# First products of a two-layer backbone: condition blocks loaded in pairs, h made pair by pair, w_in ahead of the second group's x

**Profile.** How to read it: one execution, slowest core, us unless ns; L and a number is a source line. 1 busy time by engine, 2 the same in 40 slices (tenths; PEclk the granted TensorE clock), 3 DMA queues, 4 the chain that set the end, 5 groups by cost and what they waited for, 6 DMA issues and landing times.

```text
span 1177.1 us, 27424 instructions; the slowest of 8 cores (1168.1 to 1177.1 us)
## 1 busy us (share of the span) xinstructions
PE 1092.7 (93%) x8486; PEld 533.6 (45%) x8595; DVE 791.0 (67%) x1409; ACT 554.6 (47%) x768; POOL 414.5 (35%) x512
## 2 busy tenths in 40 slices
PE   3599899899999977999999999999999999999996
PEld 1344445444444456444444444444444444444442
DVE  0314658554446435777878888888888888888864
ACT  2222232332331145256565665656666666566673
POOL 1203346431554210143443343333333333333332
PEclk9799989999999988999999999999999999999998
DMA  8899554559886986533644453444534525434232
GB/s 277 226 174 304 134 152 118 148 182 284 283 242 116 198 207 236 174 76 80 138 99 98 84 138 87 115 106 96 136 77 115 124 70 133 105 97 107 48 75 72
DMA packets 193371, 168.71 MB, mean 143 GB/s; under 512 B 137936, under 2 KB 172112, under 8 KB 187472
## 3 DMA queue, kind: packets, MB, share of 16 engines
q1 hardware_dynamic: 182000, 147.00, 46.9%
q0 software_dynamic: 2016, 11.57, 6.2%
q10 hardware_dynamic: 9216, 8.39, 2.2%
HBM read 112.36 MB, written 33.36 MB: 124 GB/s over the span
## 4 chain that ended last, share of the span: by engine, by line
PE 77%; DMA 8%; issue 5%; DVE 4%; SPq 2%; POOL 2%; ACT 1%; ACTq 0%; DVEq 0%; POOLq 0%; another core or an unknown queue 0%
PE p L840 23%; PE p L587 10%; PE p L899 9%; PE p L830 8%; PE p L859 7%; PE p L579 7%; PE p L879 7%; DMA s_adab<-ada_b 2%; DMA xb_scratch<-s_xbo 2%; DMA s_XR<-xb_scratch 2%; PE p L550 1%; SPq L1548 1%; DMA yT_scratch<-s_ya 1%; PE p L772 1%; DMA s_hTl<-s_xnl 1%
## 5 line engine op out<-in xcount | busy, mean ns | idle before, releaser
L1041 ACT ACTIVATE s_PT<-p 128x1024 bf16<-128x1024 f32 x316 | 308.1, 1020 | 123.6 <-PE p L859 123.4
L840 PE MATMUL p<-s_winc,s_hTl 128*128 128x512 bf16 x1244 | 285.6, 379 | 5.7 <-issue 4.4
L840 PEld LDWEIGHTS p<-s_winc,s_hTl 128*128 128x128 bf16 x1280 | 117.6, 98 | 167.0 <-issue 38.1
L587 PE MATMUL p<-s_hT,s_win 128*128 128x512 bf16 x751 | 173.6, 381 | 4.0 <-DVE s_vh L1097 2.8
L1482 POOL TENSOR_TENSOR s_og<-s_on,s_sgl 128x512 bf16<-128x512 f32 x64 | 95.5, 1492 | 101.9 <-DVE s_on L1337 101.0
L1316 DVE TENSOR_TENSOR s_PT<-s_PT,s_maskb 128x1024 bf16<-128x1024 bf16 x124 | 102.2, 824 | 30.8 <-ACT s_PT L1041 30.6
L1471 POOL TENSOR_TENSOR s_qr<-s_ra,s_rb 128x512 bf16<-128x512 f32 x64 | 90.3, 1412 | 91.8 <-DVE s_rb L1302 91.6
L579 PE MATMUL p<-s_win,s_hT 128*128 128x512 bf16 x496 | 117.4, 385 | 4.8 <-DVE s_hT L1082 2.0
L587 PEld LDWEIGHTS p<-s_hT,s_win 128*128 128x128 bf16 x768 | 74.2, 98 | 93.0 <-issue 11.1
L830 PE MATMUL p<-s_wout,s_yTg 128*128 128x512 bf16 x477 | 112.2, 380 | 1.5 <-DMA s_yTg<-s_syb 1.2
L899 PE MATMUL p<-s_wo,s_ogT 128*128 128x512 bf16 x466 | 107.8, 383 | 2.5 <-DMA s_ogT<-s_og 0.6
(11 more groups left out here) (164 smaller groups left out, 1548.2 us busy)
## 6 DMA issues: line engine op xcount, KB each, us to landing
s_xt<-x SPq DMA_DIRECT2D x32, 512.0 KB, 7.7
s_x1t<-x SPq DMA_DIRECT2D x32, 512.0 KB, 4.1
out<-s_x1t SPq DMA_DIRECT2D x32, 512.0 KB, 3.3
s_awst<-ada_w SPq DMA_DIRECT2D x12, 1024.0 KB, 11.7
s_awstl<-ada_w SPq DMA_DIRECT2D x12, 1024.0 KB, 8.7
s_yTg<-yT_scratch SPq DMA_DIRECT2D x13, 512.0 KB, 4.6
s_win<-w_in_ab POOLq DMA_DIRECT2D x5, 1024.0 KB, 17.5
s_winc<-w_in_c POOLq DMA_DIRECT2D x5, 1024.0 KB, 13.0
```

The costliest lines, as they stand in the source:

```text
L587: i = e.matmul(out=P.f[z][:, 0:nt], lhsT=win[:, blk, k, c * 128:(c + 1) * 128], rhs=h[:, k, :], start=k == 0, stop=k == 7)
L840: i = e.matmul(out=P.f[z][:], lhsT=hT1[k % 2][:, kk, :], rhs=winc[:, blk, kk, :], start=kk == 0, stop=kk == 7)
L1041: e.activation(out=PT[i % NP][:], in_=ap(P.f[z], 0, [[1, 1024]]), func=AF.Exp, scale=0.125).then_inc(P.free[z], 1)
```

**Timings so far.**

- time, median of 3 runs: 1200.89 us (1183.47 to 1201.02)
- time of the profiled execution: 1179.16 us
- its span, slowest core (all cores): 1177.1 us (1168.1 to 1177.1)
- granted TensorE clock, mean of each core: 0.979 to 0.985
- TensorE busy: 1092.7 us (93%)
- VectorE, ScalarE, GpSimd busy: 791.0, 554.6, 414.5 us
- chain that ended last: TensorE, DMA, issue, VectorE: 77%, 8%, 5%, 4%

**Task.**

```python
def adaln(cond, w, b):
    m = jax.nn.silu(cond) @ w + b
    return jnp.split(m, 3, axis=-1)

shift, scale, gate = adaln(c[:, None, :], ada_w[layer], ada_b[layer])
shift_c, scale_c, gate_c = adaln(c_ctx, ada_w[layer], ada_b[layer])
h = rms_norm(x, norm_g[layer]) * (1.0 + scale) + shift
# even layer, mixer_ab(h, w_in, ...):
z = h @ w_in                     # 1024 -> 2560
u, v, g_a, x_b, g_b = jnp.split(z, [A_W, 2 * A_W, 3 * A_W, 3 * A_W + B_W], axis=-1)
v = layer_norm(v, v_g)           # then a 128x128 product over the tokens of each chunk
y_a = u * sv * jax.nn.silu(g_a)
f = jnp.real(jnp.fft.fft2(x_b, axes=(1, 3), norm='ortho'))
y_b = f * jax.nn.silu(g_b)
x = x + gate * (jnp.concatenate([y_a, y_b], axis=-1) @ w_out)
# odd layer: windowed attention with a gate, then rms_norm(x, final_g)
```

**Change tried.** The condition blocks are loaded and multiplied in the order 0, 4, 1, 5, 2, 6, 3, 7, so that a shift block and its scale block come together; after each such pair modT and AB are made for its two channel chunks of 128 (a channel pair). The first group's transposes stand behind the second of these pairs. h of the first group is written one channel pair at a time, on VectorE (pairs 1 and 3) and ScalarE (pairs 0 and 2). The first four xb products are summed in four banks at once, channel pair by channel pair, two of the pairs ahead of block 7 and two behind it. In S1 they now come after only two of the second group's norms. The xb block of w_in is issued as soon as the fourth condition block has landed, the second block of w_in when x tile 5 has landed, ahead of the factors of tiles 4 to 7. Three small loads (ident, sel, ng) move from SyncE's queue to ScalarE's. The wait for the zeroed bias tiles moves behind the first weight block's issue. The functions turn_0 and xb_pair and modT_pair are new.

```diff
@@ -332,7 +332,7 @@
     awst_, scd_ = (awst0, awst1), (scd0, scd1)
 
 
-    ADA1 = (8, 9, 10, 11, 0, 1, 2, 3, 4, 5, 6, 7)
+    ADA0, ADA1 = (0, 4, 1, 5, 2, 6, 3, 7, 8, 9, 10, 11), (8, 9, 10, 11, 0, 1, 2, 3, 4, 5, 6, 7)
 
     def steps_1():
 
@@ -360,10 +360,9 @@
                 part2 += [("wt", i - 4)] + ([("wlt", i - 2)] if i < 10 else [])
         part3 = [("modT", (1, 7)), ("ar", (1, 0)), ("ar", (1, 1)), ("wcl", 2)]
         part4 = [("dturn", 0), ("dturn", 1), ("dkv", 0), ("dkv", 1), ("dkT", 0), ("dkT", 1)]
-        main = [("norm", 4)]
-        for j in range(5, 8):
-            main += [("norm", j), ("nx", j - 1)]
-        main += [("nx", 7)] + [("turn", (1, h)) for h in range(4)] + [("xb", j) for j in range(8)]
+        main = [("norm", 4), ("norm", 5), ("nx", 4)] + [("xb", j) for j in range(4)]
+        main += [("norm", 6), ("nx", 5), ("norm", 7), ("nx", 6), ("nx", 7)]
+        main += [("turn", (1, h)) for h in range(4)] + [("xb", j) for j in range(4, 8)]
         main += [("gb", (m, j)) for m in range(2) for j in range(4)] + [("swT", 0)]
         for m in range(2):
             for j in range(4):
@@ -492,7 +491,7 @@
 
     def slot_of(l, cb):
 
-        return cb if l == 0 else 12 + ADA1.index(cb)
+        return ADA0.index(cb) if l == 0 else 12 + ADA1.index(cb)
 
     def stage_of(l, cb):
 
@@ -602,18 +601,55 @@
 
 
         e.wait_ge(*C.at("ident", 0))
-        ring[0] = 0
-        for cb in range(8):
-            if cb == 6:
-                e.wait_ge(*C.at("identB", 0))
+        def modT_pair(p):
+            z, n = P.take(("modT", 0, p), 2)
+            e.wait_ge(P.free[z], n)
+            e.wait_ge(*C.at("sell", 1))
+            for cb in (p, p + 4):
+                e.wait_ge(*P.emptied(("ada", 0, cb)))
+                for ch in (2 * cb, 2 * cb + 1):
+                    i = e.matmul(out=P.f[z][:, 2 * ch:2 * ch + 2], lhsT=mod0[:, ch * 128:(ch + 1) * 128], rhs=sel[:, 256:258],
+                                 start=True, stop=True)
+            i.then_inc(P.full[z], 1)
+
+        def turn_0(kp):
+            turn_pair(("turn", 0, kp), 4, xn, (2 * kp, 2 * kp + 1), 512, (1, 3))
+
+        def xb_pair(kp):
+            if kp == 0:
+                weights(3)
                 for j in range(4):
-                    e.wait_ge(*C.at("xn", j))
-                for kp in range(4):
-                    turn_pair(("turn", 0, kp), 4, xn, (2 * kp, 2 * kp + 1), 512, (4, 5, 6, 7))
-            ada(0, cb, (0, 1))
-            if cb > 0:
-                modT_of(0, mod0, (cb - 1,), 2)
-        modT_of(0, mod0, (7,), 2)
+                    z, n = P.take(("xb", j), 4 + j)
+                    e.wait_ge(P.free[z], n)
+            e.wait_ge(*P.emptied(("turn", 0, kp)))
+            for j in range(4):
+                for kk in (2 * kp, 2 * kp + 1):
+                    i = e.matmul(out=P.f[4 + j][:], lhsT=hT[0][:, kk, j * 128:(j + 1) * 128], rhs=win[:, 3, kk, :],
+                                 start=kk == 0, stop=kk == 7)
+                if kp == 3:
+                    i.then_inc(P.full[4 + j], 1)
+
+        for p in range(2):
+            ada(0, p, (0,))
+            ada(0, p + 4, (0,))
+            modT_pair(p)
+        e.wait_ge(*C.at("identB", 0))
+        for j in range(4):
+            e.wait_ge(*C.at("xn", j))
+        turn_0(0)
+        turn_0(1)
+        ada(0, 2, (0,))
+        ada(0, 6, (0,))
+        modT_pair(2)
+        turn_0(2)
+        turn_0(3)
+        ada(0, 3, (0,))
+        xb_pair(0)
+        xb_pair(1)
+        ada(0, 7, (0,))
+        modT_pair(3)
+        xb_pair(2)
+        xb_pair(3)
         ring[:] = [0, 0, 0]
 
 
@@ -633,13 +669,11 @@
                     for j in range(4):
                         e.wait_ge(*C.at("xn", 4 * m + j))
                 turn_pair((w,) + k, 4, xn, (2 * kp, 2 * kp + 1), 512)
-            elif w == "xb":
+            elif w == "xb" and k >= 4:
                 m, j = k // 4, k % 4
                 if j == 0:
                     for kp in range(4):
                         e.wait_ge(*(C.at("hTm", (m, kp)) if m >= 3 else P.emptied(("turn", m, kp))))
-                if k == 0:
-                    weights(3)
                 proj((w, k), hT[m % 2], win, 3, j * 128)
             elif w == "v":
                 if k == 0:
@@ -907,13 +941,16 @@
             e.wait_ge(*P.filled(key))
             e.activation(out=dst[:, 0:nt], in_=P.f[z][:, 0:nt], func=AF.Silu).then_inc(P.free[z], 1)
 
+        e.dma_start(out=identF[:], in_=d_ident.ap()).then_inc(*C.landed("ident", 0, 0))
+        e.dma_start(out=sel[:], in_=d_sel.ap()).then_inc(*C.landed("sell", 0, 0))
+        e.dma_start(out=ng[:], in_=d_ng.ap()).then_inc(*C.landed("sell", 1, 0))
         e.wait_ge(*C.at("ccl", 0))
         e.activation(out=sc[:], in_=cc[:], func=AF.Silu).then_inc(*C.done("sc", 0))
         for w, k in S1:
             if (w, k) == ("norm", 4):
-                for kp in (2, 3):
+                for kp in (0, 2):
                     z, n = P.of(("turn", 0, kp))
-                    e.wait_ge(*C.at("mods", (0, 0)))
+                    e.wait_ge(*C.at("mods", (0, kp)))
                     e.wait_ge(*P.filled(("turn", 0, kp)))
                     for i, kk in enumerate((2 * kp, 2 * kp + 1)):
                         o = e.activation(out=hT[0][:, kk, :], in_=P.b[z][:, i * 512:(i + 1) * 512], func=AF.Identity,
@@ -945,7 +982,7 @@
                 if i >= 2:
                     e.wait_ge(*P.emptied(u_key(i - 2)))
                 else:
-                    e.wait_ge(*P.filled(("modT", 0)))
+                    e.wait_ge(*P.filled(("modT", 0, 3)))
                 silu((w,) + k if w == "ga" else (w, k), sga[i % 2], 512 if w == "ga" else 256)
             elif w in ("gx", "gc"):
                 l, cb = k
...
@@ -1102,14 +1139,35 @@
         e.wait_ge(*C.at("sc", 0))
         scd_of(0)
         e.wait_ge(*C.at("zero", 0))
-        for cb in range(8):
+        def modT_pair(p):
+            z, n = P.of(("modT", 0, p))
+            e.wait_ge(*P.filled(("modT", 0, p)))
+            e.tensor_copy(out=ap(modT[0], 2 * p, [[16, 2], [8, 2], [1, 2]]), in_=ap(P.f[z], 4 * p, [[1, 2], [16, 2], [2, 2]])
+                          ).then_inc(P.free[z], 1)
+            e.wait_ge(*P.emptied(("modT", 0, p)))
+            e.wait_ge(*C.at("sell", 1))
+            two = [[16, 2], [1, 2]]
+            e.scalar_tensor_tensor(out=ap(AB[0], 2 * p, two), in0=ap(modT[0], 8 + 2 * p, two), scalar=1.0, in1=ap(ng, 2 * p, [[0, 2], [1, 2]]),
+                                   op0=ALU.add, op1=ALU.mult)
+            e.tensor_copy(out=ap(AB[0], 8 + 2 * p, two), in_=ap(modT[0], 2 * p, two)).then_inc(*C.done("mods", (0, p)))
+
+        def ada_0(cb):
             ada(0, cb, mod0[:, cb * 256:(cb + 1) * 256])
-            if cb in (4, 5):
-                norm(2 * cb - 8)
-                norm(2 * cb - 7)
-        modT_of(0)
-        for kp in (0, 1):
-            turned(("turn", 0, kp), 0, 0, hT[0], (2 * kp, 2 * kp + 1), 512)
+
+        for p in range(2):
+            ada_0(p)
+            ada_0(p + 4)
+            modT_pair(p)
+        for t in range(4):
+            norm(t)
+        turned(("turn", 0, 1), 0, 1, hT[0], (2, 3), 512, 0)
+        ada_0(2)
+        ada_0(6)
+        modT_pair(2)
+        ada_0(3)
+        ada_0(7)
+        modT_pair(3)
+        turned(("turn", 0, 3), 0, 3, hT[0], (6, 7), 512, 0)
         for w, k in S1:
             if w == "nx":
                 norm(k)
...
@@ -1371,14 +1429,15 @@
         e.wait_ge(*C.at("zero", 0))
         for t in range(4):
             rstd("rstd", t, ss[t % 4], "sq")
-        e.wait_ge(*C.at("aw", ("b", 0, 7)))
-        e.wait_ge(*C.at("xl", 6))
+        e.wait_ge(*C.at("aw", ("b", 0, ADA0[3])))
         e.dma_start(out=ap(win, 3 * 4096, [[1, 4096]]), in_=d_win0.ap()[:, 3 * 4096:4 * 4096]).then_inc(*C.landed("wl", 3, 3))
-        for t in range(4, 8):
-            rstd("rstd", t, ss[t % 4], "sq")
+        e.wait_ge(*C.at("xl", 5))
         for blk in WIN0[1:]:
             e.dma_start(out=ap(win, blk * 4096, [[1, 4096]]), in_=d_win0.ap()[:, blk * 4096:(blk + 1) * 4096]
                         ).then_inc(*C.landed("wl", blk, blk))
+            if blk == 4:
+                for t in range(4, 8):
+                    rstd("rstd", t, ss[t % 4], "sq")
         for w, k in S1:
             if (w, k) == ("mix", (1, 1)):
                 e.dma_start(out=ap(tabc, 0, [[1, 1024]]), in_=d_tabc.ap()).then_inc(*C.landed("tabs", "tabc", 0))
@@ -1488,8 +1547,10 @@
             s_ = slot_of(l, cb)
             e.dma_start(out=ap(stage_of(l, cb), 0, [[1, 2048]]), in_=d_ada_w.ap()[l, :, cb * 2048:(cb + 1) * 2048]
                         ).then_inc(*C.landed("aw", (l, cb), stage_n(l, cb)))
+            if s_ == 0:
+                e.wait_ge(*C.at("zero", 0))
             if s_ >= 4:
-                e.wait_ge(*P.emptied(("ada",) + ((0, s_ - 4) if s_ < 16 else (1, ADA1[s_ - 16]))))
+                e.wait_ge(*P.emptied(("ada",) + ((0, ADA0[s_ - 4]) if s_ < 16 else (1, ADA1[s_ - 16]))))
```

(26 more changed lines are left out.)

**Estimate beforehand.** Loads bind until about 40 us, then a chain; products five to eight end near 69 against 74.7, gaining 5.5 us. Off timed runs of 1183 to 1201 that leaves 1174 to 1178, or 1195; forecast 1180 us, range 1172 to 1197.

**Effect.** Run time stayed within half a per cent, up by 0.33%.

| | before | after |
|---|---|---|
| time, median of 12 runs (lowest) | 1200.95 us (1179.83) | 1184.76 us (1183.14) |
| ratio to before, undisturbed runs | | 1.0033, 95% interval 1.0021 to 1.0045 |
| span of the profiled execution, slowest core (all) | 1177.1 us (1168.1 to 1177.1) | 1184.4 us (1169.4 to 1184.4) |
| mean span of the eight cores | 1172.6 us | 1177.7 us |
| first g_b product, mean of the eight cores | 74.83 us | 78.78 us |

The medians can't be set side by side: 7 of the 12 executions of before took 1200.9 us or more, with the cores of one die at a lower clock, and the ratio leaves such executions out. By the ratio the kernel became 0.33% slower, some 3.9 us of 1180, where 5.5 us less was forecast. The first g_b product (L587 before, L586 after) is a good mark for the front, since all eight xb products stand ahead of it in both kernels.

A forecast was written before the change was run, and what follows sets the result against it.

The forecast's parts named there:

- a hole that TensorE had between 50 and 60 us: Before the second group's transposes: TensorE works 2.68 us there; the first four xb products, 6.9 us, were to go in.
- a gain that lasts: Behind the xb products TensorE is 93% busy and w_in comes no later, so the 5.5 us stay, under 0.5%.
- The second group's last normalized tile: Ahead of the second transposes: four copies before two squares and contended loads put it at 57 to 58 us.
- The first four products were to end near 51: At the front: with the last block's products and h behind the loads, the first four xb products end near 51 us.
- The xb block of w_in was to go out near 20 us: Weight load for the xb products: issued at 44.83 us before, it was to go out near 20.
- what the products need was forecast to be there at about 43 us: Front loads: eight blocks, four x tiles and the xb block, 12.6 MB at 0.32 MB per us from 3 us on.
- Transposes and h: Second group, ahead of xb products five to eight: 4.1 us as before, so those products start near 62 us.
- w_in would come no later: Behind the xb products: the w_in loads arrive no later than before, so the 5.5 us gain lasts.
- The strongest other way: Second group: copies hold squares, contended x lands late, transposes at 65, products 69 to 76, about 1186 us; no chance stated.

**Why the prediction was wrong.**

The prediction was that the first four xb products would fill a hole that TensorE had between 50 and 60 us, that the second group's x would be a microsecond late at most, and that the last xb products would end, and g_b, the product behind them, begin 5.5 us earlier, a gain that lasts. The hole was filled and the sign was wrong: the ratio is 1.0033 (1.0021 to 1.0045), 3.9 us more.

**The main cause.** ScalarE works through its list in order, and the change put four copies of xb products in that list between the squares of x tiles 5 and 6. The four products are summed side by side, so none of the copies can begin before 56.1 us, when the first of them is complete; the last ends at 57.3. Tiles 6 and 7 had landed at 50.8 and 52.1 us and were squared at 61.9 and 62.9, against 52.9 before for the last. From that square hang the factor, the normalized tile, the transposes, h, the last four xb products and everything behind them. With those two squares moved ahead of the copies, and no other edit, the ratio to the kernel before went from 1.0033 to 0.9974 (0.9960 to 0.9989), and the first g_b product from 78.8 to 70.8 us in the mean of the cores. That one position in a list is worth about 0.6%, 7 us. The Trainium skill, "PSUM — Partial Sum Buffer", section "Engine vs sequencer instructions", states that ScalarE's queue is strictly first in, first out; the 6.24 us that ScalarE waited at the first copy, while the square of a landed tile stood behind it in the list, agree with it.

The loss from trace to trace, on the slowest cores, adds up so: the last square of the group starts 10.0 us later (62.9 for 52.9); from there to the transposes it takes 0.4 us less (3.6 for 4.0); from the transposes to the next xb product 1.5 us more (5.5 for 4.1); and from there to g_b 6.7 us less (6.9 for 13.6), because only four products are left. That is 4.4 us, the distance of the g_b starts (79.0 and 74.6). The four products that no longer stand there give their 6.7 us back in full; the 10.0 us of the late square outweigh them.

**Which steps failed.**

- The second group's last normalized tile was put at 57 to 58 us and was done at 66.2. This is the step that failed, by 8.7 us, and it has two parts. The first four products were to end near 51 and ended at 57.3: 6.3 us. From their end to that tile the prediction left 6.5 us, and it took 8.9, for the rest of the four copies and their store issues, the two squares, the factor and the normalization: 2.4 us. The prediction did name the four copies ahead of the two squares, but with everything in front of the tile it allowed about 1 us more than before. It should have been asked when the first copy can run, and not how long the copies take.
- The first four products ended late, but not mainly for the reason that their weights went out late. The xb block of w_in was to go out near 20 us and went out at 29.66, because in GpSimd's program the issue stands behind the factors of tiles 0 to 3, the last of which was ready only at 29.6. Yet what the products need was forecast to be there at about 43 us, and the weights landed at 44.8 and the bias of the last condition block at 45.9. TensorE waited 1.36 us for the weights, since until 44.5 it was busy with the product of a condition block that itself had come only at 42.5. The larger miss stands behind the landing: 8 us were left from there to the end of the products, and it took 12.5 (44.8 to 57.3). Of these 1.0 went by before the first product, the products themselves took 9.1 us where 6.9 were put (a matmul of their first half took 634 ns in the median, one of their second half 379), and 2.4 us went to the last condition block's product, its columns and its h between them.
- How the two parts weigh can be estimated. On the eight cores of the changed kernel g_b starts 21.3 to 23.7 us after the first four products end, 22.2 in the mean. Had they ended at 51, g_b would have started near 73.2 us, 1.6 ahead of the kernel before (74.8), and not 5.5. By this estimate the place of the copies alone takes most of the forecast gain, and the late end of the products turns the rest into the loss. With the squares ahead of the copies the same late end leaves a gain: 4.0 us at g_b.
- Transposes and h were taken over at 4.1 us and took 5.5. Before, the eight products began with the first group, whose h had long been ready, and VectorE finished the second group's h under them. With the first four products gone to the front, the next product needs that h itself, and TensorE waits for it (1.55 us).
- That a shift at the front lasts to the end held. The mean span grew by 5.1 us for 3.95 us at the first g_b product, and in the kernel with the squares ahead it shrank by 4.4 for 4.0. That w_in would come no later did not hold: its last three blocks went out from 65.3 us, where the last four before went out from 55.8. It cost nothing that the traces show, since TensorE waits for none of them between 60 and 160 us.

The strongest other way that the prediction named, copies that hold the squares and g_b at 76 us, about 1186 us in all, was what happened, and it went further, to 79. It had been given too little weight.

**What was not the cause.** The early w_in blocks do delay x: the same half-megabyte tiles that took 7.2 to 8.4 us to land before took 9.7 to 13.2. The first w_in block itself took 15.1 us beside the condition blocks, and 7.9 in the kernel before, where it was issued at 44.8. The Trainium skill, "DMA: Bandwidth & Descriptors", section "Queues, rings and completion order", says that each DMA engine goes round the queues that have work, a packet at a time; two queues that both get slower agree with that. For x the delay was not on the path. With the products put back as whole ones behind the transposes, and pairs and early w_in kept, the kernel ran at 0.9990 (0.9973 to 1.0008) of before, with g_b at 75.0 against 74.8 us. And with w_in issued as late as before but the products pair by pair, it was at 1.0127 (1.0099 to 1.0155), with g_b at 91.4: the products then waited for their weights until 58.0, and the squares stood behind them until 72.3. So the early weights without the pairwise products gain nothing measurable, and the pairwise products without the early weights cost 1.3%. The loads are not without a part in the changed kernel, though: with w_in late the biases of the last two condition blocks landed at 39.0 and 41.6 us, with w_in early at 42.1 and 45.9, and the first products stand behind these blocks.

Open stays how the 0.33% splits between the late end of the first products and the copies' place, beyond the estimate above, since both act through the same two squares, and what an earlier issue of w_in would give; a kernel with w_in ahead of the factors wasn't run.

**What to carry to other kernels.**

When work is moved to the front, follow what each engine that drains it has behind it in its own list. A copy of a result placed ahead of an independent step makes that step wait for the whole product, and if the step begins the next group's chain, the filled hole comes back behind it. Move the independent steps, whose data will be there, ahead of the copies, and then look at what covered the next stage's preparation before and no longer does. And ask of an early load what stands ahead of its issue in the program of the engine that issues it: here a 20 us start became 30.

**What was not expected of the hardware.**

The granted TensorE clock followed the hole. With the copies ahead of the squares it was 0.50 from 60 to 70 us on the slowest core, where TensorE had stood for 9.2 us; with the squares ahead it was 1.00 in that stretch on seven of the eight cores. 0.50 is the lower of its two levels, 1.2 GHz. A row of the second group's transposes took 1.86 us for 16 in the first case and 0.61 us for 8 in the second. On the eighth core with the squares ahead the clock was 0.51 from 60 to 70 us, and g_b started at 74.3 us there, against 68.3 to 71.5 on the others. On three cores of the changed kernel the low clock reached into the four xb products behind the transposes, which took 8.8 to 9.1 us instead of 7.07.

ScalarE's issues of the first four stores took 0.33 us each on every core with the squares ahead. In the changed kernel one or two of the four took 0.5 to 1.3 us on every core (1.31 for the second on the slowest core), for a reason that no run shows. With the squares ahead the third copy therefore ended at 58.8 us and not at 59.9, and gave the transposes their bank earlier. The expectation for that kernel allowed for neither the clock nor the stores; on the slowest cores g_b gained 8.3 us by the move, where 6.5 were expected.
